# The first fixed expert's rows by one-hot products instead of an indirect gather

## The edit

The router's VectorE part also makes, for expert 0, a one-hot table `first` (token by slot). TensorE multiplies the row tiles in `k.h` by it: 8 column blocks by 5 tiles, 40 products of 128x128, the first 20 (bank 0) ahead of the slot table's products, the other 20 (bank 1) behind them. The rows arrive turned in the banks that `keep_x` reads. In the expert stage the gather of pass 0, its turning and the wait of SyncE for it are gone; the copies of pass 0 open the stage, and buffer 0 is cleared last. Semaphore counts move by one.

```diff
@@ -900,6 +900,8 @@
         self.valr = sb("token_value_by_part", [P, 2 * NT, 5, NE], F16)
         self.SL = sb("slot_one_hot", [P, 2 * NT, P], F16)
         self.flag = sb("flags", [P, 2, NE])
+        self.first, self.own_rank = sb("first_expert_rows", [P, NT, P]), sb("first_expert_rank", [P, 3, NT])
+        self.picked = k.sem(f"route{l}_picked")
         (self.w_in, self.turned, self.kept, self.lg, self.shifted, self.exped, self.chosen,
          self.ranked, self.slots, self.tabled, self.ready) = (k.sem(f"route{l}_{n}") for n in (
              "w_in", "turned", "kept", "logits_ready", "shifted", "exped", "chosen_ready",
@@ -947,6 +949,16 @@
         pe.matmul(bank(k, 6)[:, NT * NE:(NT + 1) * NE], cst(k, "ones"), self.tot[:], start=True, stop=True
                   ).then_inc(self.ranked, 1)
 
+        def first_rows(half):
+
+            for kk in range(4 * half, 4 * half + 4):
+                for t in range(NT):
+                    R = rows_of(t)
+                    pe.matmul(bank(k, half)[:, (kk % 4) * P:(kk % 4 + 1) * P], k.h[0:R, t, kk * P:(kk + 1) * P],
+                              self.first[0:R, t], start=t == 0, stop=t == NT - 1)
+
+        pe.wait_ge(self.picked, 1)
+        first_rows(0)
         pe.wait_ge(self.slots, 1)
         for n in range(2 * NT):
             last = pe.matmul(bank(k, 7)[:, 256:256 + 5 * NE], self.SL[:, n], self.valr[:, n].rearrange("p r e -> p (r e)"),
@@ -957,6 +969,7 @@
             for n in range(2 * NT):
                 pe.matmul(bank(k, 6)[HALF * half:HALF * half + HALF, 128:128 + 2 * NE], self.SL[:, n, 0:HALF],
                           self.valr[:, n, 0:2].rearrange("p r e -> p (r e)"), start=n == 0, stop=n == 2 * NT - 1)
+        first_rows(1)
 
     def act(self, act):
         act.wait_ge(self.shifted, 1)
@@ -1034,6 +1047,12 @@
         for j in range(2):
             L(tt(self.tmp[:], self.oh[:, j], rk, ALU.mult))
             L(dve.tensor_reduce(self.rank[:, 0, j], self.tmp[:], AX, ALU.add))
+        L(dve.scalar_tensor_tensor(out=self.own_rank[:, 0:2], in0=self.rank[:, 0], scalar=1.0, in1=self.oh[:, :, :, 0],
+                                   op0=ALU.add, op1=ALU.mult))
+        L(dve.scalar_tensor_tensor(out=self.own_rank[:, 2], in0=self.own_rank[:, 0], scalar=-1.0, in1=self.own_rank[:, 1],
+                                   op0=ALU.add, op1=ALU.add))
+        tt(self.first[:], cst(k, "slot").unsqueeze(1).to_broadcast([P, NT, P]),
+           self.own_rank[:, 2].unsqueeze(2).to_broadcast([P, NT, P]), ALU.is_equal).then_inc(self.picked, 1)
         dve.tensor_copy(k.counts[:], bank(k, 6)[:, NT * NE:(NT + 1) * NE])
         rank, slot = (self.rank[:, i].rearrange("p j t -> p (j t)") for i in range(2))
         for r in range(1, 5):
@@ -1632,6 +1651,7 @@
     passes = passes_of(fixed)
     last_of = {w: j for j, (w, _, _) in enumerate(passes)}
     XS = NPASS % NW
+    CLEARED = (1, 2, 3, 0)
     plan = Plan(k, st, l)
     after = following(k, st, results_in, XG_flat, Y)
     block = st.enter_context(nc.Block())
@@ -1646,7 +1666,7 @@
 
     @block.sync
     def _(sp):
-        for i in range(fixed):
+        for i in range(1, fixed):
             sp.wait_ge(got[i], 16)
         sp.wait_ge(ordered, 1)
         for w, r in enumerate(ranks_in_turn(fixed), fixed):
@@ -1718,8 +1738,6 @@
                                      w2(slot)[:, f, 512 * half:512 * half + 512], start=f == 0, stop=f == 1)
             return last
 
-        pe.wait_ge(got[0], 16)
-        turn_x(0, P).then_inc(x_turned, 1)
         for j, (w, R, _) in enumerate(passes):
             pe.wait_ge(x_kept, 2 * (j + 1))
             pe.wait_ge(w_in[w % NW], 48 * (w // NW + 1))
@@ -1727,7 +1745,7 @@
                 pe.wait_ge(g_ready, j - 1)
             up(w % NW, j % 2, R).then_inc(h_done, 1)
             if j + 1 < NPASS:
-                pe.wait_ge(got[(j + 1) % NW], 16 * ((j + 1) // NW + 1))
+                pe.wait_ge(got[(j + 1) % NW], 16 * ((j + 1 + NW - 1) // NW))
                 turn_x((j + 1) % NW, passes[j + 1][1]).then_inc(x_turned, 1)
             if j >= 1:
                 pe.wait_ge(gT_kept, j)
@@ -1779,17 +1797,16 @@
                 act.wait_ge(put[j % NW], 16 * (j // NW))
             act.copy(*y_part(0, j % NW)).then_inc(y_kept, 1 if passes[j][1] == P else 2)
 
-        for i in range(NW):
+        keep_x(P).then_inc(x_kept, 1)
+        for i in CLEARED:
             act.mul(XG[:, i], k.cst[:, 0:D], 0.0).then_inc(cleared, 1)
-        act.wait_ge(x_turned, 1)
-        keep_x(P).then_inc(x_kept, 1)
         for j, (w, R, _) in enumerate(passes):
             act.wait_ge(h_done, j + 1)
             if j >= 1:
                 act.wait_ge(g_ready, j)
             (silu(j % 2) if R == P else silu_half(j % 2)).then_inc(silu_done, 1)
             if j + 1 < NPASS:
-                act.wait_ge(x_turned, j + 2)
+                act.wait_ge(x_turned, j + 1)
                 keep_x(passes[j + 1][1]).then_inc(x_kept, 1)
             if j >= 1:
                 keep_y(j - 1)
@@ -1832,18 +1849,17 @@
 
         ch = Chain(dve, k.dve_chain)
         ch.n = k.dve_n
+        keep_x(P).then_inc(x_kept, 1)
         ch.link(plan.experts(dve, ch))
         dve.engine_nop().then_inc(ordered, 1)
         plan.rows(dve, ch).then_inc(planned, 1)
-        dve.wait_ge(x_turned, 1)
-        keep_x(P).then_inc(x_kept, 1)
         for j, (w, R, _) in enumerate(passes):
             dve.wait_ge(silu_done, j + 1)
             if j >= 1:
                 dve.wait_ge(g_turned, j)
             gate(j % 2, R).then_inc(g_ready, 1)
             if j + 1 < NPASS:
-                dve.wait_ge(x_turned, j + 2)
+                dve.wait_ge(x_turned, j + 1)
                 keep_x(passes[j + 1][1]).then_inc(x_kept, 1)
             if j >= 1:
                 keep_y(j - 1)
@@ -1901,22 +1917,20 @@
         def fetch(j):
             if j >= fixed:
                 pool.wait_ge(planned, 1)
-            if j >= NW:
-                pool.wait_ge(x_turned, j - NW + 1)
+            if j > NW:
+                pool.wait_ge(x_turned, j - NW)
             else:
-                pool.wait_ge(cleared, j + 1)
+                pool.wait_ge(cleared, CLEARED.index(j % NW) + 1)
             gather(j % NW, passes[j][1], get(j), got[j % NW])
 
-        for j in range(min(fixed, NW)):
-            fetch(j)
-        for j in range(min(fixed, NW), NW):
+        for j in range(1, NW):
             fetch(j)
         for j, (w, R, col) in enumerate(passes):
             if j + NW < NPASS:
                 fetch(j + NW)
             elif j + NW == NPASS:
                 pool.wait_ge(further_ready, 1)
-                pool.wait_ge(x_turned, j + 1)
+                pool.wait_ge(x_turned, j)
                 gather(XS, P, k.get[l][:, NPASS:NPASS + 1], e_got)
             pool.wait_ge(y_kept, 2 * j + 2)
             scatter(j % NW, R, k.put[l][:, col:col + 1], put[j % NW])
```

## What the kernel has to compute

```python
def moe_ffn(h, router_w, router_bias, w1, w3, w2):
    ...
    logits = jnp.dot(tok, router_w, preferred_element_type=jnp.float32)
    scores = jax.nn.softmax(logits, axis=-1)
    ...
    gate = gate / gate.sum(-1, keepdims=True)
    combine = (jax.nn.one_hot(eidx, N_EXPERTS, dtype=jnp.float32) * gate[..., None]).sum(1)
    a = jnp.einsum('md,edf->mef', tok, w1)
    b = jnp.einsum('md,edf->mef', tok, w3)
    g = jax.nn.silu(a) * b * combine.astype(tok.dtype)[..., None]
    return jnp.einsum('mef,efd->md', g, w2).reshape(n, t, d)
```

## Baseline

| | layer 0 | layer 1 |
|---|---|---|
| products of the slot table start (L952) | 535.34 us | in the rows below |
| VectorE's last operation of the routing (L1063) | 537.24, 0.17 long | 822.17, 0.17 long |
| first clearing of a row buffer (L1783) | 538.48 | in the rows below |
| first weight load of the stage issued (L1658) | 548.24 | 832.21 |
| first up product starts, and the 16 take | 547.47, 9.74 | in the rows below |

### Its profile

The page is one execution under the profiler, slowest core; times in us unless marked ns, Lnnn a source line. Parts: engine busy times, 40 slices in busy tenths (PEclk is TensorE's granted clock), DMA queues, the critical chain, the costliest instruction groups (busy, mean ns, idle before and its releaser), DMA issues. The chain is left out here.

```text
span 1045.9 us, 10611 instructions
## 1 busy us (share of the span) xinstructions
PE 911.8 (87%) x3755; PEld 526.2 (50%) x3755; DVE 395.2 (38%) x985; ACT 189.4 (18%) x475; POOL 210.4 (20%) x269
## 2 busy tenths in 40 slices
PE   5999999999899987999729998995696399999976
PEld 4744456666567664534524454442575244544432
DVE  0023344433532145565361411113994514211127
ACT  2200111321321143101120122111231211111110
POOL 0024234432242220001010122111220101222111
PEclk8999999999999997599759999998796599999998
DMA  8072589376367765241418799997454296999934
GB/s 294 16 255 78 204 301 349 105 274 237 136 206 266 257 245 180 91 141 41 142 34 301 263 332 366 345 347 256 166 167 159 61 319 222 357 361 346 325 134 176
DMA packets 120004, 231.53 MB, mean 221 GB/s; under 512 B 12905, under 2 KB 80033, under 8 KB 119167
## 3 DMA queue, kind: packets, MB, share of 16 engines
q1 hardware_dynamic: 109742, 208.82, 58.6%
q0 software_dynamic: 10208, 22.02, 5.9%
HBM read 217.45 MB, written 64.06 MB: 269 GB/s over the span
## 5 line engine op out<-in xcount | busy, mean ns | idle before, releaser
L432 PE MATMUL banks<-expert_w_a,xT 128*128 128x512 f32 x576 | 257.7, 601 | 1.6 <-ACT glu_gate L606 1.2
L432 PEld LDWEIGHTS banks<-expert_w_a,xT 128*128 128x128 f32 x576 | 152.4, 270 | 88.6 <-issue 45.1
L1895 POOL DMA_INDIRECT results<-moe_results,result_rows x34 | 34.7, 1019 | 284.4 <-DVE moe_results L1831 177.6
L1695 PE MATMUL banks<-expert_w_a,moe_rowsT 128*128 128x512 f32 x160 | 80.1, 658 | 10.7 <-issue 8.6
L1819 DVE TENSOR_TENSOR moe_gated<-moe_silu,banks 128x256 f32<-128x256 f32 (+1 forms) x34 | 12.5, 366 | 197.3 <-ACT moe_silu L1770 155.8
L652 DVE TENSOR_TENSOR qk_rows<-banks,b_in_chunk 128x512 f32<-128x512 f32 x24 | 16.6, 690 | 159.3 <-PE banks L432 106.7
L1695 PE MATMUL banks<-expert_w_b,moe_rowsT 128*128 128x512 f32 x160 | 72.3, 606 | 0.5 <-DVE moe_rowsT L1815 0.5
L1695 PEld LDWEIGHTS banks<-expert_w_a,moe_rowsT 128*128 128x128 f32 x160 | 32.9, 212 | 53.9 <-issue 50.4
L579 ACT ACTIVATE probs<-scores,neg_max 128x128 f32<-128x128 f32 (+1 forms) x96 | 39.8, 416 | 106.1 <-DVE neg_max L670 105.5
L1245 PE MATMUL banks<-expert_w_a,mixT 128*128 128x512 f32 (+1 forms) x120 | 54.7, 612 | 0.6 <-ACT mixT L1329 0.6
L791 POOL TENSOR_TENSOR rope_parts<-qk_rows,constants 128x128 f32<-128x128 f32 x24 | 17.4, 723 | 183.6 <-DVE qk_rows L652 183.6
(11 more groups left out here) (343 smaller groups left out, 1241.1 us busy)
## 6 DMA issues: line engine op xcount, KB each, us to landing
expert_w_a<-in_moe_w SPq DMA_DIRECT2D x48, 1024.0 KB, 12.0
expert_w_b<-in_moe_w SPq DMA_DIRECT2D x48, 1024.0 KB, 12.2
expert_w_a<-in_w_in SPq DMA_DIRECT2D x10, 2048.0 KB, 8.5
out_s_attn<-in_cache_attn_w SPq DMA_DIRECT2D x8, 2044.0 KB, 15.8
expert_w_b<-results SPq DMA_DIRECT2D x12, 512.0 KB, 5.4
sample_key_query<-in_cache_attn_w SPq DMA_DIRECT2D x16, 256.0 KB, 9.2
sample_key_query<-sample_q SPq DMA_DIRECT2D x16, 256.0 KB, 10.0
expert_w_a<-in_cache_attn_w SPq DMA_DIRECT2D x16, 256.0 KB, 4.1
```

The source lines that it names most:

```text
L432: last = pe.matmul(bank(k, u % 2), tile_cols(kk, c // 3, t), W[:, (c + 1) % 2, kk], start=kk == 0, stop=kk == KT - 1)
L1695: last = pe.matmul(bank(k, 2 + b), XT[:, kk], w13(slot)[:, kk], start=kk == 0, stop=kk == KT - 1)
L1895: pool.indirect_dma_start(out=out, out_offset=bass.IndirectOffsetOnAxis(ap=rows, axis=0), in_=Y[:, slot, 0:n], in_offset=None, bounds_chec ...
```

## A guess before measuring

The prediction took a chain of waits from routing to the first expert product as the bound, with nothing busy for long; 2 x 2.6 us saved, plus about 1.2 for the clock, gave 1039.5 us, range 1033.5 to 1045.

## Timing with the edit

Run time went up by 1.7%.

The changed kernel takes 1063.23 us (median of 4 runs, 1061.14 to 1069.34), the kernel before 1045.78 in the same session: a ratio of 1.0168, 95% interval 1.0135 to 1.02. It is slower, by about 17 us (1.7%).

What follows compares the result with a forecast made beforehand.

Steps and rivals of the forecast that it cites:

- the wait for clearing, gather and turning: Ahead of the first expert product: 9.2 us, of which only two copies, about 0.8, remain; gross gain 8.4 per layer.
- the price of one product: TensorE's 40 new 128x128 products: priced from eight turnings at 0.25 us each at the low clock, 0.13 at the high.
- The clock: TensorE's new products: the first 20 run at the low clock, the second 20 mostly at the high one, in some 3.5 us.
- The first half: First 20 products, ahead of the slot tables: start about 817.7, run low, end 822.7; tables start 2.4 us later.
- the gain of 2.6: Net per layer: the first expert product starts near 830.1 us in layer 1, 2.6 us earlier; layer 0 has the same shape.
- the clock of the first up products: After a shorter wait of about 2 us, a held clock saves 2 to 3 us per layer; somewhat under an even chance.
- VectorE's three new operations: In front of the stage: two tiny operations and one over 128x640, together 1.2 us.
- The shift reaches the end in full: Behind the first expert product: later weight loads depend on finished passes, so the 2.6 us shift should reach the end.
- The prediction's strongest way to slower: If weight loads do not overlap the new products, each 0.5 us, the 40 end some 11 us later: about 1064; slower 0.08.

## Afterwards

### Why the prediction was wrong

**The main cause.** The change moves work into the chain that costs more than the wait it removes. Per layer the 40 float32 products take 2 x 10.98 us of TensorE; some of it runs while VectorE still makes the slot tables, and about 19 us stand in the chain from the routing to the first up product (the first product of the expert stage). Taking the wait for clearing, gather and turning out of that chain was worth 8.4. With the products put alone into the kernel before, their results unused, it took 1082.35 us (one run); with eight of the forty products left, and all else of the change in place, 1034.47, faster than the 1046.1 that the kernel before took beside them. The products, and nothing behind them, make the loss.

**The step that failed** is the price of one product. It was read from the row of the eight turnings (products with the identity, 128x128), 1.97 us at the low clock, 0.25 each, as an operation "of that shape". But that row says x8, one instruction for each turning, while the row of the eight up products says x16, two for each float32 product. In the program a turning is `pe.transpose`, an up product `pe.matmul`, and the new products are of the second kind: 0.549 us each at the low clock, more than twice the price in the sum. As 16-bit products, at the same places and the same clock, they took 0.153 each. The Trainium skill, "FP8 and Floating Point Precision", section "TensorE Precision Notes", says that true float32 takes four passes through the array; the factor of 3.6 here is near that.

**The clock** was the second miss. The products stand in two halves of twenty, one ahead of the slot tables and one behind them. The first half was expected at the low level, the second mostly at the high one, in 3.5 us. The granted clock was 0.50 in both, in both layers, through all 44 us. With unused products of 128x512 ahead of them it was 1.00 throughout, a half took 6.08 us, and the kernel 1045.75, level with before. So with the clock raised the loss of 17 us is gone, but not even the high clock makes a gain of this.

Both misses together: slot tables 8.4 us later instead of 2.4, and 7.4 us more behind them (13.95 from tables to stage, where the forecast had 6.6). That is 13.4 us a layer, the distance from 2.6 won to 10.7 lost. The price is the larger part: 6.0 us in the first half (10.98 against 5.0) and 2.6 in the second (6.08 at the high clock against 3.5), 8.6 together, which alone turns the gain of 2.6 into a loss; the clock of the second half is the other 4.9.

The forecast also counted 1.2 us for the clock of the first up products, should it hold across a shorter wait. It was 0.50 ahead of that wait, so there was nothing to hold; and with the clock raised it was 1.00 across the wait of 2 us, fell to 0.50 during the up products, and these took 8.83 us, as long as the 8.77 of before.

**What was right.** VectorE's three new operations take 1.15 us (1.2 in the forecast). The stage opens with 0.77 us to its first up product (0.8 in the forecast), a gain of 8.4 a layer. The shift reaches the end in full: the time behind the first up product of layer 1 differs by 0.3 us. That holds although the stage's first weight load falls back against that product: in layer 1 it is issued 6.8 us after it starts, where before it was issued 0.5 us ahead of it. The first up products still run partly at the low clock, 8.95 us in layer 1 (8.77 before), so nothing was won there; layer 0 won 1.0 (9.74 to 8.76).

**The prediction's strongest way to slower** had nearly the right price, 0.5 us a product, and the right time, 1064 us, but for another reason, weight loads that do not overlap the products; that it came so near is partly luck. What the rows show is two instructions for a product, each at 0.274 us, near a turning's 0.25. In the 10.90 us of the first half the profile has weight loads busy for 9.12 us beside products busy for 10.87, so the records do lie side by side; but the ends of products are modelled there, and no run measures what part of the 0.274 us a load is. This way was given too little a chance (0.08 for slower), since the x16 beside the x8 already stood in the rows of before.

**Open.** The profiled execution, 1069.34 us, is the longest of four, and the others are 5 to 8 us shorter at a mean granted clock of 0.911 to 0.917 (0.906 in this one). So the layers of the traces add up to a loss of 21.5 us, the medians to 17.4. That the clock rose in the shorter runs during the products would fit, but there is no trace of them, and it need not be the products: the kernel before alone ranged from 1042.49 to 1051.27 us over 19 runs, at 0.921 in the shortest and 0.907 in the longest.

### What to carry to other kernels

Before a product replaces a transfer, take its price from a row with the same operation and type, not just the same tile shape, and read the instruction count beside it: a turning, a float32 product and a 16-bit product of 128x128 took 0.25, 0.55 and 0.15 us at the same clock. Price work behind a wait at the low clock unless a row shows it otherwise: here the products ran at 0.50 from end to end, and even where the clock stood at 1.00 through a 2 us wait it fell to 0.50 in the work behind it. Then ask when the engines in front would have been done without the new work: only what fits into that gap is free, and a half that stands behind the last of them is paid in full.

### What the runs showed of the hardware

- 10.9 us of products without a break, twice in each layer with only 1.8 us of short 16-bit products between, did not raise the granted clock from 0.50, while it rose during the first up products (0.79 on average over 8.9 us). After unused products had raised it, it held at 1.00 under the very same products. The Trainium skill, "TensorE: Matmul & The Clock Gate", Part 1, says that "the default state is throttled, and activity releases the throttle"; this trace shows steady activity that did not release it.
- The fifth row tile has 8 rows, and its products cost no less: in the changed kernel the 32 instructions on 8 rows are busy for 497 ns each on average, the 128 on full tiles for 441. These times of neighbours overlap, but the spacing agrees: where only a full tile was multiplied, eight instructions took 2.08 us, 0.26 each, and with the short tile among them forty took 10.98, 0.274 each.
- The high clock made the float32 products only 1.8 times as fast (10.98 to 6.08 us for twenty, granted clock 0.50 to 1.00), not twice.
